# A new order of VectorE's work in the first mixer, and the last output half applied and stored as two quarters

### What is the reference?

```python
def first_block(x, ...):
    h = rmsnorm(x, norm_mix_g[l])
    proj = h @ w_in[l]
    (lru_x, lru_gate, m_qk, m_v, m_o, m_i, m_f,
     s_q, s_k, s_v, g_a, g_b, g_c) = jnp.split(proj, split_points, axis=-1)
    xa = causal_dwconv(lru_x, conv_lru_w[l])
    ya = rg_lru(xa, ...)
    ya = (ya * jax.nn.gelu(lru_gate)) @ w_out_lru[l]
    qk = jax.nn.silu(causal_dwconv(m_qk, conv_mlstm_w[l]))
    mq, mk = jnp.split(qk, 2, axis=-1)
    hb = mlstm_chunkwise(mq, mk, m_v, m_i + mlstm_ig_b[l], m_f + mlstm_fg_b[l])
    yb = (jax.nn.sigmoid(m_o) * from_heads(hb)) @ w_out_mlstm[l]
    hc = stick_breaking_attention(s_q, s_k, s_v)
    yc = from_heads(hc) @ w_out_sb[l]
    merged = (jax.nn.sigmoid(g_a) * ya + jax.nn.sigmoid(g_b) * yb + jax.nn.sigmoid(g_c) * yc)
    x = x + merged @ w_o[l]
    ...   # gated feed-forward, then a final rmsnorm

def second_block(x, mem, ...):
    ...   # gating / MoBA / convolution mixer, cross attention, each with a norm behind it
    h = rms_norm(x, pre_ffn_g[l])
    f = jnp.square(jax.nn.relu(h @ w_ff1[l])) @ w_ff2[l]
    return x + rms_norm(f, post_ffn_g[l])
```

### What does the change do?

On VectorE, in the first mixer: the small vector work `vectors()` moves from behind the qk groups into `if_rows`, between the rows given to ScalarE and the wait for its logarithm; one `split_low` ahead of the qk scaling goes, so that its group is split by the next `ahead_of`; the mLSTM convolution moves ahead, from behind the sqk scaling to both sides of the second vo half; `lru_input` goes ahead of `mlstm_scores`; and the masks of the stick-breaking scores become a function of their own, called behind one more split. TensorE calls `sb_sums` at the fourth instead of the third k tile of gate 4. GpSimd does its v2 splits ahead of `ln_rstd` instead of behind it. At the end, the second token tile's right half is applied in two quarters of 256 columns; the first of them is stored from ScalarE's queue, the other from the sync engine's.

```diff
--- before.py
+++ after.py
@@ -476,7 +476,8 @@
 
         TURN_BANK = (4, 5, 6, 7), (5, 6, 7, 4)
         NORM_GAIN = ["norm_mix_g", "norm_ffn_g", "pre_mix_g_2", "mem_g_2", "pre_x_g_2", "pre_ffn_g_2"]
-        X_READY_END = 4 + 4 + 2 + 5 * TT
+        END = [(0, slice(0, NB)), (0, slice(NB, D)), (1, slice(0, NB)), (1, slice(NB, NB + T)), (1, slice(NB + T, D))]
+        X_READY = 4 + 4 + 2 + 3 * TT
         FINAL, POST = 6, 7
         SQRT_2_PI = math.sqrt(2 / math.pi)
         block = ctx.enter_context(nc.Block())
@@ -549,12 +550,11 @@
                                  src[row:row + n * P, c:c + cw].rearrange("(k p) n -> p k n", p=P))\
                       .then_inc(raw_in[g % RAW], 16)
 
-            for t in range(TT):
-                for c in range(2):
-                    sp.wait_ge(sem.x_ready, X_READY_END - 2 * TT + 1 + 2 * t + c)
-                    sp.dma_start(out[t * P:(t + 1) * P, c * NB:(c + 1) * NB], x[:, t, c * NB:(c + 1) * NB])\
-                      .then_inc(sem.stored, 16)
-            sp.wait_ge(sem.stored, 32 * TT)
+            for i, (t, cut) in enumerate(END):
+                if i != 3:
+                    sp.wait_ge(sem.x_ready, X_READY + i + 1)
+                    sp.dma_start(out[t * P:(t + 1) * P, cut], x[:, t, cut]).then_inc(sem.stored, 16)
+            sp.wait_ge(sem.stored, 16 * len(END))
 
         @block.gpsimd
         def _(pool):
@@ -700,8 +700,8 @@
             ahead_of("q2", "C")
             ahead_of("k2", "C")
             ahead_of("za", "T")
+            ahead_of("v2", "T")
             ln_rstd()
-            ahead_of("v2", "T")
             ahead_of(("kv", 1), "C")
             ahead_of(("kv", 2), "T")
             post_norm(0)
@@ -1103,6 +1103,9 @@
                     act.wait_ge(sem.post_sum, 8 + 2 * t + 2)
                     act.wait_ge(sem.left_sum, t + 1)
                     f(rstd[:, k:k + 1], sums[:, t, 1:2], ACT.Sqrt, bias=var[:, k:k + 1]).then_inc(sem.post_sd, 1)
+                t, cut = END[3]
+                act.wait_ge(sem.x_ready, X_READY + 4)
+                act.dma_start(out[t * P:(t + 1) * P, cut], x[:, t, cut]).then_inc(sem.stored, 16)
 
             def x_exp(i):
 
@@ -1452,6 +1455,7 @@
                 dve.wait_ge(sem.bias_in, me.seen("bias_in", 32))
                 ts(rows[0:4, 0, :], bank[6][0:4, T:2 * T], if_bias[:, 1:2], None, ADD)
                 ts(rows[0:4, 1, :], bank[6][0:4, 0:T], if_bias[:, 0:1], None, ADD).then_inc(sem.if_rows, 1)
+                vectors()
                 dve.wait_ge(sem.log_f, me.seen("log_f"))
                 r = [rows[0:4, i, :] for i in range(6)]
                 stt(r[0], r[0], 0.0, r[2], MIN, SUB).then_inc(sem.dve_step, 1)
@@ -1540,6 +1544,8 @@
                 dve.wait_ge(sem.sb_ln, me.seen("sb_ln"))
                 for h in range(4):
                     stt(sb_a[:, h, :], bank[4 + h][:, 0:DIAG], 0.0, sb_a[:, h, :], MAX, ADD).then_inc(sem.sb_sp, 1)
+
+            def sb_masks():
                 dve.wait_ge(sem.consts, 4)
                 dve.wait_ge(sem.sb_sp, me.seen("sb_sp", 4))
                 keep = f32(neg_tri_r).unsqueeze(1).broadcast_to([P, 4, P])
@@ -1804,8 +1810,7 @@
                     dve.wait_ge(sem.post_sd, t + 1)
                     dve.reciprocal(rstd[:, k:k + 1], rstd[:, k:k + 1]).then_inc(sem.dve_step, 1)
                     dve.wait_ge(sem.dve_step, me.step())
-                    for c in range(2):
-                        cut = slice(c * NB, (c + 1) * NB)
+                    for cut in (cut for tile, cut in END if tile == t):
                         stt(x[:, t, cut], xn[:, t, cut], rstd[:, k:k + 1], x[:, t, cut], MUL, ADD)\
                             .then_inc(sem.x_ready, 1)
 
@@ -1860,24 +1865,22 @@
             ahead_of_half("qk", 0)
             lru_conv()
             ahead_of_half("qk", 1)
-            vectors()
-            split_low(me.used + LEAD + 1)
             scaled_in((m_x[:, 0:2, 3:], m_x[:, 2:4, 3:]), sem.qk_in, 1.0)
             ahead_of("ifsv", "T")
             ahead_of_half("vo", 0)
             if_rows()
+            mlstm_conv(range(0, 1))
             ahead_of_half("vo", 1)
+            mlstm_conv(range(1, 4))
             ahead_of_half("sqk", 0)
             mlstm_cols()
             ahead_of_half("sqk", 1)
             scaled_in((s_q, s_k), sem.sqk_in, 0.125, 1.0)
-            mlstm_conv(range(0, 2))
             ahead_of_half(("gate", 0), 0)
-            mlstm_conv(range(2, 4))
             mlstm_qk()
             ahead_of_half(("gate", 0), 1)
+            lru_input()
             mlstm_scores()
-            lru_input()
             ahead_of(("gate", 1), "T")
             lru_scan()
             mlstm_out()
@@ -1885,6 +1888,7 @@
             ahead_of(("gate", 2), "T")
             sb_scores()
             ahead_of_half(("gate", 3), 0)
+            sb_masks()
             sb_halves()
             ahead_of_half(("gate", 3), 1)
             for b in range(2):
@@ -2514,7 +2518,7 @@
             pe.wait_ge(sem.gate_in, 4)
             products(("gate", 3), "T")
             pe.wait_ge(sem.gate_in, 6)
-            products(("gate", 4), "T", at={2: sb_sums})
+            products(("gate", 4), "T", at={3: sb_sums})
             sb_out()
             pe.wait_ge(sem.gate_in, 8)
             products(("gate", 5), "T", at={4: turn_mem})
```

### What does the profiler show before the change?

How to read it: one execution, slowest core, us unless ns; L and a number is a source line. 1 busy time by engine, 2 the same in 40 slices (tenths; PEclk the granted TensorE clock), 3 DMA queues, 4 the chain that set the end, 5 groups by cost and what they waited for, 6 DMA issues and landing times.

```text
span 763.8 us, 10432 instructions
## 1 busy us (share of the span) xinstructions
PE 753.1 (99%) x4305; PEld 654.8 (86%) x4305; DVE 517.6 (68%) x588; ACT 402.5 (53%) x508; POOL 68.5 (9%) x78
## 2 busy tenths in 40 slices
PE   9999999999999999999999999999999999999997
PEld 8988788888988888888899888789887988888885
DVE  5857966695656666666769989774547655656554
ACT  6466479643644454444653486663547533444442
POOL 2000002030000000000133422020003000000000
PEclk9999999999999999999999999999999999999999
DMA  9765364546566545665465445365235565555431
GB/s 305 231 197 208 109 231 127 204 140 191 171 228 204 171 166 166 191 208 210 165 218 186 162 144 188 111 239 180 89 112 184 173 221 197 188 178 194 157 133 56
DMA packets 74439, 136.19 MB, mean 178 GB/s; under 512 B 4478, under 2 KB 28952, under 8 KB 74392
## 3 DMA queue, kind: packets, MB, share of 16 engines
q1 hardware_dynamic: 72456, 131.33, 51.6%
q10 hardware_dynamic: 1936, 4.19, 1.7%
HBM read 134.46 MB, written 1.05 MB: 177 GB/s over the span
## 4 chain that ended last, share of the span: by engine, by line
PE 79%; DVE 12%; issue 3%; ACT 3%; SPq 1%; DMA 1%; POOL 1%; DVEq 0%; ACTq 0%; POOLq 0%
PE wide L2025 54%; PE bank L2025 22%; DVE arena L1437 4%; DVE low L1321 3%; PE bank L2143 2%; ACT arena L719 2%; ACT high L719 1%; DMA raw<-in_w_in_dram 1%; POOL low L574 1%; SPq L519 1%; SPq L541 1%; DVE arena L1420 0%; DVE arena L1513 0%; DVE arena L1435 0%; DVE arena L1571 0%
## 5 line engine op out<-in xcount | busy, mean ns | idle before, releaser
L1321 DVE TENSOR_TENSOR low<-raw,high 128x2048 fp32r<-128x2048 f32 (+1 forms) x115 | 259.9, 2278 | 113.4 <-ACT high L719 110.6
L719 ACT ACTIVATE high<-raw 128x2048 fp32r<-128x2048 f32 (+1 forms) x130 | 234.2, 1820 | 124.5 <-PE wide L2025 88.5
L2025 PE MATMUL wide<-act_hl,high 128*128 128x256 f32 (+1 forms) x1184 | 297.3, 330 | 0.0
L2025 PE MATMUL wide<-act_hl,low 128*128 128x256 f32 x832 | 235.6, 283 | 0.1
L2025 PEld LDWEIGHTS wide<-act_hl,high 128*128 128x128 f32 x1184 | 199.9, 190 | 22.4
L2025 PE MATMUL wide<-high,act_hl 128*128 128x512 f32 (+1 forms) x560 | 177.9, 391 | 2.0 <-DVE low L1321 1.2
L2025 PEld LDWEIGHTS wide<-act_hl,low 128*128 128x128 f32 x832 | 158.2, 190 | 1.2 <-issue 0.2
L2025 PEld LDWEIGHTS wide<-high,act_hl 128*128 128x128 f32 x560 | 104.9, 189 | 25.8 <-issue 3.2
L2025 PE MATMUL wide<-low,act_hl 128*128 128x512 f32 (+1 forms) x280 | 108.0, 386 | 0.0
L2025 PE MATMUL bank<-high,hid_l 128*128 128x512 f32 x216 | 84.7, 392 | 0.2 <-DVE hid_l L1636 0.2
L2025 PE MATMUL bank<-high,hid_h 128*128 128x512 f32 x216 | 84.3, 390 | 0.0
(11 more groups left out here) (208 smaller groups left out, 674.1 us busy)
## 6 DMA issues: line engine op xcount, KB each, us to landing
raw<-in_w_ff_dram SPq DMA_DIRECT2D x32, 1024.0 KB, 5.3
raw<-in_w_in_dram SPq DMA_DIRECT2D x28, 1024.0 KB, 5.2
raw<-in_w_ffn_in_dram SPq DMA_DIRECT2D x44, 512.0 KB, 4.9
raw<-in_w_ffn_out_dram SPq DMA_DIRECT2D x11, 1024.0 KB, 6.5
raw<-in_w_xkv_dram SPq DMA_DIRECT2D x8, 1024.0 KB, 5.0
raw<-in_w_o_dram SPq DMA_DIRECT2D x4, 1024.0 KB, 5.0
raw<-in_w_out_dram SPq DMA_DIRECT2D x4, 1024.0 KB, 6.3
raw<-in_w_xq_dram SPq DMA_DIRECT2D x4, 1024.0 KB, 5.0
```

The costliest lines, as they stand in the source:

```text
L719: return act.activation(dst, src, func, **k)
L1321: tt(part(low, g), part(raw, g), f32(part(high, g)), SUB).then_inc(sem.low_by_dve, 1)
L2025: return pe.matmul(dst, lhs, rhs, start=start, stop=stop, skip_group_check=loose)
```

### How fast was the old version?

| | |
|---|---|
| median of three runs | 764.88 us (764.15 to 765.18) |
| profiled execution, its own time | 765.51 us |
| span in the profile | 763.8 us |
| TensorE (PE) busy | 753.1 us, 99% |
| TensorE weight load (PEld) busy | 654.8 us, 86% |
| VectorE (DVE) busy | 517.6 us, 68% |
| ScalarE (ACT) busy | 402.5 us, 53% |
| GpSimd (POOL) busy | 68.5 us, 9% |
| mean granted TensorE clock | 0.996 |
| DMA | 136.19 MB, mean 178 GB/s |

### What happened to the run time?

Run time stayed within half a per cent, up by 0.34%.

The changed kernel takes 766.82 us (median of 16 runs, 764.44 to 769.11), the kernel before beside it 764.34 us (median of 16, 763.86 to 765.41). The ratio is 1.0034, 95% interval 1.0026 to 1.0041: slower by a third of a per cent, where 761.4 us had been forecast. The profiled execution took 767.46 us, with a span of 765.7 us and a mean granted clock of 0.995.

What follows compares the result with a forecast made beforehand. TensorE, busy for 99% of the span, was taken to bound the kernel. Waits 2.1 + clock 1.6 + tail 0.1 - new wait 0.3 = 3.5 us gained, so 761.4 us, range 760.3 to 763.5 us.

Steps and rivals of the forecast that it cites:

- nothing for the swap on GpSimd: GpSimd's v2 splits ahead of the layer norm's rstd: counted as neither gain nor loss, 0 us.
- TensorE's waits of 0.3, 0.6 and 1.2 us: First mixer: waits for the scaled qk, the silu product and low parts of a weight all go, 2.1 us gained.
- a fall of the clock worth 1.6 us: First mixer: lowered clock around the longer low-part wait goes with the waits, 1.5 us behind it plus 0.1 us before.
- The forecast's other 0.1 us of clock: First mixer, stretch before the main fall: granted clock of 0.90, counted as 0.1 us of the 1.6 us.
- The masked sums: A new small wait around the masked sums, whose low halves come later: 0.3 us taken off the gain.
- The tail: End of the kernel: applying and storing in quarters, last store no earlier, only smaller, 0.1 us gained.
- The strongest way to the other side: TensorE waits about 2 us at the masked sums, clock and a just-in-time weight cost more: about 766 us; slower 0.05.

### Why was the prediction wrong?

**The step that failed: "nothing for the swap on GpSimd".** The change lets GpSimd make a weight's low part (one subtraction over 128x2048) ahead of the layer norm's statistics instead of behind them, and the prediction gave this no price. No row of the second mixer stood behind that zero: the prediction's rows end at 200 us, but for one of the tail. The swap is the main cause of the slower time. With only this order put back the changed kernel took 761.53 us, ratio 0.9956 to the kernel before; the same swap alone, in the kernel before, took 768.34 us, ratio 1.0048. The effect was therefore shown both ways, 5.3 us in the one kernel (766.82 - 761.53) and 3.8 us in the other (768.34 - 764.54).

**How it costs.** GpSimd's subtraction takes 4.75 us. A `SCALAR_TENSOR_TENSOR` of VectorE's depthwise convolution (one tap each) with two inputs in SBUF, 0.48 us in the median, did not run beside it in the second mixer: one took 4.86 us, and eight taps took 8.00 us instead of 3.62. Before the change the subtraction waited behind the statistics, which VectorE computes after these taps, so the two did not meet there. After it, the second attention scores and their maxima came 4.4 us late on VectorE (8.00 - 3.62), ScalarE sat idle for 6.89 us waiting for them where it had been 2.52 us, and TensorE waited 1.1 us for the scores and 2.5 us for what ScalarE makes of them. A wait of 0.5 us for GpSimd's low part, which the swap does remove, is all that stands on the other side: 1.1 + 2.5 - 0.5 = 3.1 us net. Traces agree, with 3.2 to 3.3 us: from the start of the eight taps to TensorE's last product it takes 317.75 us in the kernel before with the swap alone (442.36 to 760.11), against 314.55 us in the kernel before (443.54 to 758.09) and 314.48 us in the changed kernel with the swap undone (439.48 to 753.96).

This agrees with the Trainium skill, page "SBUF — State Buffer", section "SBUF: two separate sides": VectorE and GpSimd share a pair of ports as an exclusive lock, which whoever starts first keeps for the whole instruction, and VectorE needs it for an operation in a 2-port mode, or for one with two SBUF inputs while GpSimd's reads SBUF, as its subtraction does. The durations in the traces agree with that; a lock on a port is not seen in them itself: held were the convolution (two SBUF inputs) and a float32 `TENSOR_SCALAR` of 128x256 (2.25 us instead of 0.4 us), whose mode no trace names; not held were the attention scores, which read one input from PSUM (1.94 us for four beside the subtraction, 1.91 us without it), and the maxima with one input (1.81 us for two). With the taps moved behind the scores and GpSimd's order left as changed, the scores and maxima ran beside GpSimd at full speed, both waits of TensorE went, and only the taps were held. This rules out that GpSimd holds VectorE as a whole. This order took 765.67 us all the same, as GpSimd's next low part came earlier and held the next taps, behind which TensorE waited 2.5 us. That the layer norm's rstd would come too late, the other reading of the swap, is not it either: GpSimd sat idle for 2.49 us before it, waiting for VectorE.

**The clock.** TensorE's granted clock fell from 2.4 to 1.2 GHz behind the 2.5 us wait in the profiled execution of the changed kernel, which reads as 3.4 us more. Two traces that share both waits show nearly the same price: from the start of the eight taps to TensorE's last product it takes 320.87 us in the changed kernel (438.99 to 759.86), where the clock fell, and 317.75 us in the kernel before with the swap alone, where it did not: 3.1 us. The fall does not happen in every execution. The one run of the changed kernel with a mean clock of 0.998 took 764.44 us, the four with 0.991 took 768.84 to 769.11 us. 764.44 us is 2.9 us above the 761.53 us of the kernel with the swap undone, close to the net of the waits; the median of 766.82 us lies 5.3 us above it. The remaining 2.4 us go with a lower clock, but no run isolates them, and the mean clock does not order the times fully: of eleven runs with 0.995, seven took 765.67 to 766.18 us and four 767.46 to 767.87 us. What sets these two groups apart stays open. A part of the mean clock costs nothing, as it also counts a fall when TensorE has no work left (0.58 over 760 to 764 us in the kernel before).

**The first mixer: the waits went as forecast, the size came near partly by luck.** The prediction was that moving the convolution into VectorE's idle time, the scan's input ahead of the scores and the masks behind a low part would take away TensorE's waits of 0.3, 0.6 and 1.2 us and with them a fall of the clock worth 1.6 us. All of these waits went. With the swap undone, so that the first mixer and the tail were all that changed, the kernel gained 3.0 us by the medians, 3.5 us having been forecast. That its 761.53 us is so near to the forecast 761.4 us is luck: the 3.5 us were taken off 764.88 us, a median of three, where sixteen runs gave 764.34 us. The term of the sum that was mis-sized here is the clock. It was read from one profiled execution (765.51 us, mean clock 0.996) and counted in full, but by their times and mean clocks most other runs did not have it: of 13 runs of the kernel before, five with a mean clock of 0.996 took 765.28 to 765.85 us and eight with 0.998 or 1.0 took 763.95 to 764.61 us. What the median gains through it is thus less than 1.6 us. Where the clock did fall it cost less, too. Between the same two groups of TensorE's transposes, one near 44 us and the sixteen behind the stick-breaking part, it takes 94.47 us in the kernel before (44.28 to 138.75), and 93.27 us in the kernel before with the swap alone (44.34 to 137.61), which has the same code up to there and no fall: 1.2 us. (The forecast's other 0.1 us of clock, for 90 to 92 us, is 0.10 x 2.00 = 0.2 us over the whole stretch; TensorE was busy for 1.08 us of it.) With the new order the same stretch takes 90.73 us, both in the changed kernel (43.48 to 134.21) and with the swap undone (43.95 to 134.68). So apart from the clock the mixer gave 93.27 - 90.73 = 2.5 us there, of which the listed waits of 0.6 and 1.2 us are 1.8 (the one of 0.3 us lies ahead of it, at 38 us); what gave the other 0.7 us is not shown. The sixteen transposes in the kernel before, in the same with the swap alone, and in the changed kernel with the swap undone:

```profile
138.75 1.75 PE bank L2143 x16
137.61 1.75 PE bank L2143 x16
134.68 1.75 PE bank L2147 x16
```

**The masked sums: no new wait.** 0.3 us were set aside for a wait where the masks now come later and the sums are taken one k tile (128 rows of a weight) later. No such wait is in the trace of the changed kernel.

**The tail: nothing.** 0.1 us were expected from applying and storing the last half in quarters. From TensorE's last product to the end it takes 5.8 us instead of 5.7. The forecast said that the last store would begin no earlier, and it begins slightly later: a quarter takes 0.40 us where the half took 0.7 us, but the last one is ready 1.55 us after the first application began (761.68 to 763.23 us), where the half was ready after 1.41 us.

**The strongest way to the other side was put in the wrong place.** A kernel slower than before was given 5%, by a wait of some 2 us at the masked sums and a fall of the clock behind it, at about 766 us. The median of 766.82 us came near to that, but that is luck: the waits and the fall stand in the second mixer, behind the swap that was priced at nothing, and not at the masked sums.

### What carries over to other kernels?

Work moved on GpSimd is priced by what VectorE does in those microseconds, not by GpSimd's own load: put its long instructions beside VectorE work of the kinds that kept their time here (two inputs of which one is in PSUM, or a reduction of one), and away from chains of two-input instructions on SBUF that something waits for. One input alone is no safe sign, as the float32 `TENSOR_SCALAR` was held too. A hold shows as a longer instruction and not as a wait, so compare the longest with the median duration of a group; in the kernel before, the second mixer's convolution already had a mean of 705 ns over a median of 480. The same hold costs nothing where nobody waits: in the kernel before, eight taps took 7.99 us beside a low part of GpSimd at 418.36 us, and TensorE did not wait there. Where a stall is followed by a lower clock, look at several runs before its price is counted: here the stalls stood in every trace with the code that makes them, the fall of the clock only in some.

### What did the runs show of the hardware that I had not expected?

- One 128x2048 float32 subtraction on GpSimd (4.75 us) stretched a single VectorE instruction from 0.48 to 4.86 us; the scores, with one input in PSUM, were not touched (1.94 us for four inside such a subtraction, 1.91 us without one).
- The same 0.9 us wait in the first mixer was followed by a granted clock of 0.62 over 4 us in one profiled execution and by 1.00 in another, of a kernel with the same code up to there.
- Taking one collision away made another: with the taps behind the scores, GpSimd's next low part came 7 us earlier and held the next eight taps for the same 8.00 us.
